# First halves of two convolved feed-forward layers by quarters, with modulation sums on GpSimd and weight sums on VectorE

## What was changed

`up1` and `up4` are computed by quarters: 24 tiles of 16 blocks each, seven parts of four matmuls with 256 columns. The weight sums of these tiles are made on VectorE, one tile ahead; the modulation sums stay on GpSimd, with two weight buffers in place of three and one row for the scaled product in place of two. TensorE takes the modulation groups 0 to 15 between tiles, two per three tiles, group 0 behind tile 0. The down stages stay plain. The sum buffers of the later quartered layers change places.

```diff
+QUARTERED = {1: FF1, 4: FF1, 6: FF2, 8: FF2, 9: FF2, 11: FF2}
+CONVOLVED = (1, 4)
+DOWNS = {6: FF2, 8: FF2, 9: FF2, 11: FF2}
...
-            x = B[:, 20:24, :] if g % 2 == 0 else D[:, 5:9, :]
+            x = D[:, 5:9, :] if g % 2 == 0 else B[:, 20:24, :]
...
+        FIRST_POOL_TILE = sum(QUARTERED[n] for n in CONVOLVED)
+
+        def weight_sums_ready(eng, name, p):
+
+            g = QUARTER_TILES[name, p]
+            if g < FIRST_POOL_TILE:
+                eng.wait_ge(S("vector_weight_sums"), g + 1)
+            else:
+                eng.wait_ge(weight_sums, g - FIRST_POOL_TILE + 1)
...
-        ada_landed = [S(f"ada_landed{j}") for j in range(3)]
+        ada_landed = [S(f"ada_landed{j}") for j in range(2)]
 
         def ada_weights(g):
-            return B[:, 6 * (g % 3):6 * (g % 3) + 6, :].rearrange("p a (b c) -> p (a b) c", c=P)
+            return B[:, 6 * (g % 2):6 * (g % 2) + 6, :].rearrange("p a (b c) -> p (a b) c", c=P)
 
         def ada_sum(g):
-            return B[:, 18 + g % 2, 0:3 * P]
+            return B[:, 12 + g % 2, 0:3 * P]
+
+        ADA_SCALED = D[:, 9, 0:3 * P]
...
+        def ada_columns(g):
+
+            return bank[7][:, 16:19]
...
+        def groups_after(p):
+
+            return [g for g in range(16) if 3 * (g + 1) // 2 - 1 == p]
...
-                if g >= 3:
-                    po.wait_ge(S("ada_summed"), g - 2)
+                if g >= 2:
+                    po.wait_ge(S("ada_summed"), g - 1)
...
-                        scaled = B[:, 20 + k % 2, 0:3 * P].rearrange("p (n c) -> p n c", c=P)
+                        if k > 1:
+                            po.wait_ge(S("pool_step"), (2 * DB - 2) * g + 2 * k - 1)
+                        scaled = ADA_SCALED.rearrange("p (n c) -> p n c", c=P)
                         po.tensor_scalar(scaled, part, c, None, ALU.mult).then_inc(S("pool_step"), 1)
                         po.wait_ge(S("pool_step"), (2 * DB - 2) * g + 2 * k)
                         i = po.tensor_tensor(total, total, scaled, ALU.add)
...
-            def up_conv(n, layer):
-                begin(f"up{n}")
-                for f in range(2 * FF1):
-                    project(lambda k: H[:, k, :], DB, normed(n) if f == 0 else settled)
-                    if f % 3 == 2:
-                        columns(GROUPS * layer + f // 3)
+            def ada_group(g):
+                pe.wait_ge(S("ada_summed"), g + 1)
+                if ada_count(g):
+                    pe.wait_ge(S("ada_taken"), ada_count(g))
+                for j in range(3):
+                    mm(ada_columns(g)[:, j:j + 1], ada_sum(g)[:, j * P:(j + 1) * P], const("ones")[:, 0:1], True, True,
+                       S("ada_full") if j == 2 else S("ada_column"))
 
             def down_conv(n, layer):
                 begin(f"down{n}")
-                m0 = AT[f"up{n}"][0]
-                hidden = lambda k: done(pe, m0 + 2 * k + 1)
+                name = f"up{n}"
+                hidden = lambda k: part_is_taken(pe, name, k, "MUL")
+                part_is_copied(pe, name, FF1 - 1, "p1")
+                part_is_taken(pe, name, FF1 - 1, "P5")
...
                         quarter(what, name, p, 4, 0, H, up_sums, True, True, ready)
+                    if n in CONVOLVED:
+                        for g in groups_after(p):
+                            ada_group(GROUPS * CONVOLVED.index(n) + g)
...
+            def up_gelu(n, layer):
+
+                name, taps = f"up{n}", FF1 * layer
                 w = lambda j: V[:, j + (VAT["ff_conv_w"] + layer * 3 * FF1 + 2 * FF1), :]
                 b = lambda j: V[:, j + (VAT["ff_conv_b"] + layer * FF1), :]
-                for j in range(FF1):
-                    m = m0 + 2 * j
-                    full(act, m)
-                    if j >= 2:
-                        done(act, m - 3)
-                    a(TM[:, j % 2, :], pbank(m)[:, :], ACT.Identity, scale=w(j), bias=b(j)).then_inc(S("tap_ready"), 1)
-                    done(act, m)
-                    a(TM[:, 2 + j % 2, :], TM[:, j % 2, :], ACT.Gelu_apprx_tanh).then_inc(S("gelu_ready"), 1)
+
+                def gelu(p):
+                    act.wait_ge(S("taps_added"), taps + p + 1)
+                    a(GATE, GATE, ACT.Gelu_apprx_tanh).then_inc(S("gelu_ready"), 1)
+
+                for p in range(FF1):
+                    part_is_full(act, name, p, "P1")
+                    if p >= 2:
+                        part_is_taken(act, name, p - 2, "P6")
+                    a(copy_of("p1", p), part_bank("P1"), ACT.Identity).then_inc(part_copied, 1)
+                    if p:
+                        gelu(p - 1)
+                    part_is_taken(act, name, p, "P3")
+                    a(GATE, z_of(p), ACT.Identity, scale=w(p), bias=b(p)).then_inc(S("tap_ready"), 1)
+                gelu(FF1 - 1)
...
+            def weight_sum(name, p):
+
+                g, x, w = QUARTER_TILES[name, p], sums_of(name, p), tile_weights(TILE_OF[name, p])
+                w11, w12, w21, w22 = (w[:, o:o + 7:2, :] for o in (0, 1, 8, 9))
+                tile_landed(dve, TILE_OF[name, p])
+                if g >= 2:
+                    part_is_full(dve, *QUARTER_NAMES[g - 2], "P3")
+                own(tt(x[:, 0], w21, w22, ALU.add))
+                own(tt(x[:, 1], x[:, 0], w11, ALU.subtract))
+                tt(x[:, 2], w11, w21, ALU.subtract)
+                tt(x[:, 3], w12, x[:, 1], ALU.subtract).then_inc(S("vector_weight_sums"), 1)
+
+            def up_gelu(n, layer):
+                name, done_taps = f"up{n}", FF1 * layer
                 w = lambda tap, j: V[:, j + (VAT["ff_conv_w"] + layer * 3 * FF1 + tap * FF1), :]
-                m0, taps = AT[f"up{n}"][0], FF1 * layer
-                for j in range(FF1):
-                    m, mu = m0 + 2 * j, m0 + 2 * j + 1
-                    t = TM[:, j % 2, :]
-                    dve.wait_ge(S("tap_ready"), taps + j + 1)
-                    own(stt(t[:, 1:], pbank(m)[:, 0:T - 1], w(1, j), t[:, 1:], ALU.mult, ALU.add))
-                    took(stt(t[:, 2:], pbank(m)[:, 0:T - 2], w(0, j), t[:, 2:], ALU.mult, ALU.add), m)
-                    dve.wait_ge(S("gelu_ready"), taps + j + 1)
-                    full(dve, mu)
-                    took(tt(A[:, j, :], TM[:, 2 + j % 2, :], pbank(mu)[:, :], ALU.mult), mu)
-                    if j % 3:
-                        columns(GROUPS * layer + j // 3 * 2 + j % 3 - 1)
+
+                def taps(p):
+                    z = z_of(p)
+                    dve.wait_ge(S("tap_ready"), done_taps + p + 1)
+                    own(stt(GATE[:, 1:], z[:, 0:T - 1], w(1, p), GATE[:, 1:], ALU.mult, ALU.add))
+                    stt(GATE[:, 2:], z[:, 0:T - 2], w(0, p), GATE[:, 2:], ALU.mult, ALU.add).then_inc(S("taps_added"), 1)
+
+                def gated(p):
+                    dve.wait_ge(S("gelu_ready"), done_taps + p + 1)
+                    tt(A[:, p, :], GATE, upper_of(p), ALU.mult).then_inc(part_taken, 1)
+
+                token_sum(n)
+
+                for p in range(FF1):
+                    p1, u2, u3, u4 = (copy_of(what, p) for what in ("p1", "u2", "u3", "u4"))
+                    upper = upper_of(p)
+                    part_is_copied(dve, name, p, "p1")
+                    part_is_full(dve, name, p, "P2")
+                    tt(z_of(p)[:, half0], p1, part_bank("P2"), ALU.add).then_inc(part_taken, 1)
+                    if p:
+                        for g in groups_after(p - 1):
+                            columns(GROUPS * layer + g)
+                        taps(p - 1)
+                    part_is_full(dve, name, p, "P6")
+                    tt(u2, p1, part_bank("P6"), ALU.add).then_inc(part_taken, 1)
+                    part_is_taken(dve, name, p, "P6")
+                    if p + 1 < FF1:
+                        weight_sum(name, p + 1)
+                    part_is_full(dve, name, p, "P5")
+                    tt(u4, u2, part_bank("P5"), ALU.add)
+                    part_is_full(dve, name, p, "P7")
+                    tt(u3, u2, part_bank("P7"), ALU.add).then_inc(part_taken, 1)
+                    part_is_taken(dve, name, p, "P7")
+                    tt(upper[:, half1], u3, part_bank("P5"), ALU.add).then_inc(part_taken, 1)
+                    part_is_full(dve, name, p, "P4")
+                    tt(upper[:, half0], u3, part_bank("P4"), ALU.add).then_inc(part_taken, 1)
+                    if p:
+                        gated(p - 1)
+                    part_is_full(dve, name, p, "P3")
+                    tt(z_of(p)[:, half1], u4, part_bank("P3"), ALU.add).then_inc(part_taken, 1)
+                taps(FF1 - 1)
+                for g in groups_after(FF1 - 1):
+                    columns(GROUPS * layer + g)
+                gated(FF1 - 1)
...
+                    if k == DB - 2 and name.endswith("out"):
+                        weight_sum({"hy_out": "up1", "at_out": "up4"}[name], 0)
```

(133 more changed lines are left out.)

## The computation

```python
def conv_ffn(h, w_up, conv_w, conv_b, w_down):      # w_up 1024 x 6144, w_down 3072 x 1024
    g, u = jnp.split(h @ w_up, 2, axis=-1)
    g = causal_dwconv(g, conv_w, conv_b)            # three taps along the tokens
    return (jax.nn.gelu(g, approximate=True) * u) @ w_down
...
c_act = jax.nn.silu(c)
mods = (c_act @ ada_w[i] + ada_b[i])                # ada_w[i] 1024 x 9216, two of them
```

## Baseline

| | |
|---|---|
| measured, median of 3 | 4392.84 us (4392.62 to 4395.09) |
| profiled execution, its own time | 4400.04 us |
| its span | 4398.2 us |
| TensorE busy | 4247.2 us (97%) |
| VectorE busy | 1546.4 us (35%) |
| ScalarE busy | 683.6 us (16%) |
| GpSimd busy | 1722.9 us (39%) |
| mean granted TensorE clock | 0.967 of full speed |

### Profiler output for the unedited kernel

The page is one execution under the profiler, slowest core; times in us unless marked ns, Lnnn a source line. Parts: engine busy times, 40 slices in busy tenths (PEclk is TensorE's granted clock), DMA queues, the critical chain, the costliest instruction groups (busy, mean ns, idle before and its releaser), DMA issues.

```text
span 4398.2 us, 40701 instructions
## 1 busy us (share of the span) xinstructions
PE 4247.2 (97%) x15992; PEld 2725.3 (62%) x15992; DVE 1546.4 (35%) x2854; ACT 683.6 (16%) x1404; POOL 1722.9 (39%) x1584
## 2 busy tenths in 40 slices
PE   7999999999999999999999999999999989989998
PEld 3444444445644444588853478888887447837887
DVE  4442110136411101333235634324433754454332
ACT  2321010022411100100013510001001231211000
POOL 0008888401388884144410034443442043003443
PEclk9999999998999999999999999999999899989999
DMA  3114444211044332122221022222222132112222
GB/s 117 48 58 168 161 148 149 83 63 48 29 167 163 148 144 86 62 87 87 89 70 39 20 77 87 84 89 77 87 91 72 58 96 77 30 40 85 87 82 72
DMA packets 125070, 387.45 MB, mean 88 GB/s; under 512 B 37648, under 2 KB 40720, under 8 KB 111440
## 3 DMA queue, kind: packets, MB, share of 16 engines
q1 hardware_dynamic: 109568, 302.56, 20.6%
q0 software_dynamic: 15312, 82.28, 4.9%
HBM read 376.40 MB, written 8.39 MB: 87 GB/s over the span
## 4 chain that ended last, share of the span: by engine, by line
PE 94%; DVE 3%; ACT 2%; issue 0%; DMA 0%; POOL 0%; DVEq 0%; ACTq 0%; POOLq 0%
PE bank L755 92%; DVE temporary L2529 1%; PE bank L1189 1%; ACT normed L1436 0%; PE bank L1096 0%; DVE normed L1875 0%; DMA vector_columns<-in_vectors_dram 0%; ACT temporary L1436 0%; ACT area_b L1436 0%; DVE rstd L1890 0%; PE bank L1318 0%; DVE area_a L2342 0%; ACT squares L1436 0%; ACT L1436 0%; DVE temporary L2040 0%
## 5 line engine op out<-in xcount | busy, mean ns | idle before, releaser
L755 PE MATMUL bank<-normed,weight_ring 128*128 128x512 f32 (+2 forms) x4080 | 1513.4, 528 | 17.3 <-DVE normed L1881 5.8
L755 PEld LDWEIGHTS bank<-normed,weight_ring 128*128 128x128 f32 (+1 forms) x4080 | 780.5, 193 | 699.3 <-issue 638.0
L755 PE MATMUL bank<-area_a,weight_ring 128*128 128x512 f32 (+1 forms) x1776 | 636.2, 515 | 8.3 <-issue 8.1
L755 PEld LDWEIGHTS bank<-area_a,weight_ring 128*128 128x128 f32 x1776 | 339.2, 192 | 282.0 <-issue 259.5
L705 POOL TENSOR_TENSOR area_b<-weight_ring 128x512 f32<-128x512 f32 (+1 forms) x68 | 84.3, 1239 | 1079.7 <-issue 509.6
L755 PE MATMUL bank<-area_b,weight_ring 128*128 128x256 f32 (+3 forms) x1616 | 500.1, 457 | 5.8 <-issue 2.8
L667 POOL TENSOR_SCALAR area_b<-area_b,small_columns 128x384 f32<-128x384 f32 x336 | 417.7, 1243 | 0.0
L755 PEld LDWEIGHTS bank<-area_b,weight_ring 128*128 128x128 f32 (+2 forms) x1616 | 302.9, 188 | 178.0 <-issue 147.0
L669 POOL TENSOR_TENSOR area_b<-area_b 128x384 f32<-128x384 f32 x336 | 334.5, 995 | 28.0
L755 PE MATMUL bank<-area_b 128*128 128x256 f32 (+2 forms) x1200 | 258.6, 378 | 16.2 <-ACT area_d L1436 16.2
L705 POOL TENSOR_TENSOR area_d<-weight_ring 128x512 f32<-128x512 f32 (+1 forms) x68 | 84.3, 1239 | 447.7 <-PE bank L755 422.6
(11 more groups left out here) (286 smaller groups left out, 4498.7 us busy)
## 6 DMA issues: line engine op xcount, KB each, us to landing
weight_ring<-in_weights_dram SPq DMA_DIRECT2D x387, 512.0 KB, 4.6
weight_ring<-in_weights_dram SPq DMA_DIRECT2D x56, 1024.0 KB, 4.8
area_b<-in_weights_dram POOLq DMA_DIRECT2D x48, 1024.0 KB, 5.5
area_b<-in_weights_dram POOLq DMA_DIRECT2D x48, 512.0 KB, 6.6
weight_ring<-in_weights_dram SPq DMA_DIRECT2D x40, 384.0 KB, 4.3
weight_ring<-in_weights_dram SPq DMA_DIRECT2D x24, 256.0 KB, 4.0
low_scratch<-area_d SPq DMA_DIRECT2D x16, 256.0 KB, 2.1
area_d<-low_scratch SPq DMA_DIRECT2D x16, 256.0 KB, 2.8
```

The lines of the kernel that those rows point to most:

```text
L755: i = pe.matmul(out, lhsT, rhs, start=start, stop=stop)
```

## Measured

The kernel now needs 0.84% more time.

The changed kernel takes 4431.45 us (median of four runs, 4427.22 to 4432.48) against 4393.96 before: a ratio of 1.0084, with a 95% interval of 1.0066 to 1.0101. It is slower by 37.5 us; 50 us faster was forecast.

The account below looks back on a forecast made before the run. TensorE was taken to bound both convolved up stages, with GpSimd's modulation groups limiting the gain: 25 us saved per layer, 50 together, from 4393.96 us gave 4344 us, range 4322 to 4364.

Parts of the forecast that it names:

- TensorE's own gain: In both convolved up stages, tiles of 12.5 us make 301 us against about 343: 42 us per layer, together 84.
- GpSimd would set the pace: In the up stages TensorE asks for two modulation groups per three tiles, 37.5 us, and gets them in 38.8.
- its single scaled row costs something: In GpSimd's modulation sums, six multiplications per group wait 0.09 us; a group goes from 18.83 to about 19.4 us.
- The down stages kept their pace: The down stages, which stay plain, were to keep their pace.
- the length of a group: GpSimd's groups of 19.4 us, first sum near 362.7, put group 14 at 634 and the stage's end at 660.
- the price of a weight sum: On VectorE, four weight sums per tile of the up stages were to take 0.69 us each.
- VectorE uncritical: In the up stages VectorE was to need about 9 of 12.5 us per tile and not become the limit.
- The rival: Busier VectorE stretches GpSimd's steps by a seventh, 22.2 us per group; each layer ends 16 us later, 4425 us; slower 0.05.

## Review

### Why the prediction was wrong

The kernel got slower, 4431.45 us against 4393.96, because the operations that the change gave to VectorE read both operands from SBUF, and such operations and GpSimd's steps hold each other up. GpSimd's group of modulation sums grew from 18.83 to 22.08 us, and TensorE, which must take two groups per three tiles, could go no faster than that. With operations of the same size and number on VectorE, but one operand of each taken from a PSUM bank, the group took 19.58 us and the kernel 4351.49 us: the collision is worth 80 us, more than the whole loss. The other way round, four additions with two SBUF operands per pair of products, put into the old kernel, stretched its group from 18.83 to 20.34 us.

- **Right: TensorE's own gain.** The forecast said that by TensorE alone a layer would gain 42 us. With the wait for the modulation sums taken away the kernel took 4321.35 us, 74 below the kernel before (4395.59 beside it), and one up stage was 38 us shorter. The quartered tile costs nearly what the existing quartered layers had shown.
- **Right: GpSimd would set the pace, and its single scaled row costs something.** The forecast was 19.4 us per group with the row alone; 19.58 was measured when nothing in the loop collided. Each multiplication that has to wait for the addition before it starts 0.09 us after that addition's end. The down stages kept their pace, as forecast: the second took 169.7 us of matmuls before and after.
- **Wrong: the length of a group.** The sum put group 14, the last modulation sum but one of the stage, at 634 us, from 14 groups of 19.4 behind a first sum at 362.7. It came at 676.7, from groups of 22.08 behind a first sum at 367.2. This is the step that failed, and it turned 50 us gained into 37 us lost. The first up stage ended 705.61 - 685.49 = 20 us later than before, and the second added another 16 (1603.72 - 1567.59 = 36 at its end).
- **Wrong: the price of a weight sum.** The forecast priced a weight sum at 0.69 us and found VectorE uncritical at 9 of 12.5 us. The row that it took the 0.69 us from was a product with one operand in PSUM. In the changed kernel the weight sums, taps and gated products took 0.78 to 1.15 us in the mean. VectorE did not become the limit even so; what mattered is what it did to GpSimd, and a busy share doesn't show that.
- **The rival was named, and given 0.05.** A busier VectorE that stretches GpSimd to 22.2 us per group was to give 4425 us. The number was nearly exact; its condition was told too loosely, and its stretch of a seventh came from no row. A busy VectorE as such does no harm: with the same number of operations, one operand in PSUM, GpSimd's steps kept their lengths. Two operands in SBUF do.

The trace of the kernel before held the evidence. In its quartered layers, where GpSimd made the weight sums, VectorE and GpSimd met in each tile, and every second time VectorE was the one to be held up:

```profile
1912.57 0.68 DVE L2193 TENSOR_TENSOR area_a<-area_d 128x512 f32<-128x512 f32 x1
1913.29 1.37 DVE L2181 TENSOR_TENSOR area_b<-area_a 128x256 f32<-128x256 f32 x1
1914.70 0.42 DVE L2182 TENSOR_TENSOR area_b<-area_a,area_b 128x256 f32<-128x256 f32 x1
```

```profile
1911.40 1.27 POOL L708 TENSOR_TENSOR area_d<-weight_ring 128x512 f32<-128x512 f32 x1
1912.75 1.63 POOL L710 TENSOR_TENSOR area_d<-weight_ring,area_d 128x512 f32<-128x512 f32 x1
```

Two VectorE operations of one form (L2181, L2182) take 1.37 and 0.42 us, and the long one lies over a GpSimd step. That step is itself 1.63 us long, where the one before it, of the same form, took 1.27; it began while a VectorE product with two SBUF operands (L2193) was running. Every one of the 44 operations of L2181 took 1.37 us in that trace; the prediction passed over it.

The Trainium skill, "SBUF — State Buffer", section "SBUF: two separate sides", states that a VectorE operation with two SBUF inputs and a GpSimd operation that reads SBUF take a shared pair of ports by turns, the first keeping it for its whole instruction. The traces agree on which operations are hit: 0.69 to 1.48 us with two SBUF operands, 0.41 unchanged with one in PSUM. They agree on the order as well where it can be read: VectorE's weight sum that began at 379.68 ended at 381.16, 0.54 us after the GpSimd addition that it lay over had ended (379.25 + 1.37 = 380.62).

The change's own part in this is twofold. Relieving the weight sums alone brought 42 of the 80 us (4389.06 us, the median of runs that spread over 18 us), and relieving the taps and gated products as well, which lost their PSUM operand because the quarters are put together in SBUF, brought the other 38.

### What to carry to other kernels

Before work is moved to VectorE beside a busy GpSimd, list for each operation where its operands lie; price those with two SBUF operands by a row of that kind taken while GpSimd works, not by a row with a PSUM operand. Look for outliers of one form in the old trace (1.37 beside 0.42 us): they are the collision at small scale. And where TensorE takes another engine's results at fixed places in its program, that engine's period is a floor for the stage, so a stretch of 13% there (22.08 against 19.58 us) can cost more than a saved eighth of the products brings.

### What the runs showed of the hardware

- The collision goes both ways. Four VectorE additions per pair of products in the old kernel made GpSimd's longest multiplication 2.29 us where it had been 1.25, and VectorE's own additions up to 1.52 us where 0.68 is the least.
- TensorE's granted clock fell after short waits. In the changed kernel TensorE waited 3.07 us for a sum and then ran at half clock for some microseconds; the first 16 records of the tile took 6.66 us against 3.62 in the next tile, which had no wait before it:

```profile
632.42 1.23 PE L811 MATMUL bank<-constant_matrices,area_b 128*128 128x1 f32 x6 [3.07 <-POOL area_b L725]
633.51 6.66 PE L811 MATMUL bank<-normed,weight_ring 128*128 128x256 f32 x16
...
648.64 3.62 PE L811 MATMUL bank<-normed,weight_ring 128*128 128x256 f32 x16
```

  After all eight waits for a sum in that stage (3.07 to 7.59 us) the first records were as slow, 0.38 us each or more against 0.23; with the waits taken away the stage ran at a granted clock of 0.99. The clock just before the wait, after it, and in the next tile (third number from the end):

```profile
627.50:629.30 1.80, 1.80 (x9) 1.29 (x7) 1.76 (x5) 0.00 (x0) 1.72 (x2) 1.00 0.25 50
633.40:636.40 3.00, 3.00 (x9) 2.46 (x9) 0.00 (x0) 0.00 (x0) 2.88 (x4) 0.50 0.83 243
648.60:652.00 3.40, 3.40 (x17) 2.99 (x17) 1.02 (x2) 1.20 (x2) 3.12 (x4) 1.00 0.84 292
```

  The 0.50 is the 1.2 GHz level, the 1.00 that of 2.4 GHz. So 29.1 us of waits understate what TensorE lost in the stage; most of the rest was time in which it would have waited for GpSimd anyhow, which is argued from the pace of the groups and not shown by a run of its own.
